# A transformer block with 32 experts on one core: second passes while the weights are on chip, a split float32r scatter, and half of the hidden rows earlier

### What is the reference?

```
logits = h @ w_router + b_router                     # 256 x 32
top_v, top_i = top_k(logits, 4); gates = softmax(top_v)
for each expert e and each token that chose it:
    u = x @ w_mlp1[e] + b_mlp1[e]                    # 1024 -> 2048
    x_glu = minimum(u[0::2], 7); x_lin = clip(u[1::2], -7, 7)
    a = x_glu * sigmoid(1.702 * x_glu) * (x_lin + 1)
    y[token] += gate * (a @ w_mlp2[e] + b_mlp2[e])   # 1024 -> 1024
```

### What does the change do?

An expert's passes follow one another. PE reads from the list how many passes an expert has (one or more) and how many came earlier, and repeats the same pass in a loop while the slots keep the weights; SP frees a slot only when the expert's last pass has used it; the passes over reloaded weights are gone. The list now has an entry for every pass (up to 48), and DVE, ACT and SP read it from the start. DVE's and ACT's loops run over all passes.

In the scatter the selection is plain (0 or 1) and float32r. The row is weighed by its gate, which two new products of one column bring to the places, and split into two float32r parts, the first written by ACT, the second by DVE; both are scattered, so a pass has eight products of float32r in place of four of float32. Both tiles of the scatter stand behind the turn of half 0.

In the last piece of the first matrix the products of half 0 come first and raise a semaphore of their own, on which DVE starts.

The gates' turn and the second bias move behind the last pass; the sums are first cleared by four products with zeros. POOL clears the new float32r tiles once.

```diff
+MAXP = E + S * TOPK // CAP
+LISTED = MAXP + 4
...
         def fill(e, j, slot):
...
+            def passes_to(e):
+                return sp.value_load(listi[0:1, bass.ds(e, 1)], min_val=1, max_val=MAXP)
+            def left_by(until, j):
+                sp.wait_ge(moe_used, until * N_MOE + (j + 1))
...
-            for g in range(N_MOE, 4 * N_MOE):
-                if g >= ALL:
-                    sp.wait_ge(weights_used, C_MOE + g - ALL + 1)
+            for g in range(N_MOE, ALL):
+                fill(g // N_MOE, g % N_MOE, g % ALL)
+            sp.wait_ge(r_dve, R_LIST)
+            for g in range(ALL, 4 * N_MOE):
+                held, j = divmod(g - ALL, N_MOE)
+                if g == ALL or j == 0:
+                    until = passes_to(held)
+                left_by(until, j)
                 fill(g // N_MOE, g % N_MOE, g % ALL)
...
-            n_over = sp.value_load(listi[0:1, 32:33], min_val=0, max_val=MAXOVER)
-            with sp.If(n_over > 0):
-                with sp.Fori(0, n_over) as i:
...
+            pool.memset(placesT[:].rearrange("p a b -> p (a b)").bitcast(U32), 0).then_inc(cleared, 1)
+            pool.wait_ge(sq_ready, TT + 4 * TT)
+            pool.memset(ys_both[:].rearrange("p a b -> p (a b)").bitcast(U32), 0).then_inc(cleared, 1)
...
+            def clear_sums():
+                for g in range(4):
+                    pe.matmul(PS[:, g, :], zeros[:], b1s[:, 0, :], start=True, stop=False, skip_group_check=True)
...
             def scatter(tiles, last=False):
                 for t in tiles:
-                    for h in range(2):
-                        mm = pe.matmul(PS[:, 2 * t + h, :], selgT[h * CAP:(h + 1) * CAP, t, :],
-                                       ys[h * CAP:(h + 1) * CAP, :], start=False, stop=last, skip_group_check=True)
+                    for part in range(2):
+                        for h in range(2):
+                            mm = pe.matmul(PS[:, 2 * t + h, :], placesT[h * CAP:(h + 1) * CAP, t, :],
+                                           ys_both[h * CAP:(h + 1) * CAP, part, :], start=False, stop=(last and part == 1),
+                                           skip_group_check=True)
...
-                    for k in range(2):
-                        for h in range(2):
-                            for c in range(2):
+                    order = [(k, h) for k in range(2) for h in range(2)] if j < 3 else [(k, h) for h in range(2) for k in range(2)]
+                    for k, h in order:
+                        for c in range(2):
...
+                        if j == 3 and (k, h) == (1, 0):
+                            mm.then_inc(s.first_half, 1)
                     mm.then_inc(s.used, 1)
-                    if opening and j == 1:
-                        turn_gates()
                 pe.wait_ge(s.sel, nth(2))
                 gather(s)
-                if opening:
-                    second_bias()
-                    keep_busy(4, 6)
-                else:
-                    pe.wait_ge(s.ys, nth(1))
-                    scatter((0,))
                 turn_hidden(0, 6)
-                if not opening:
-                    scatter((1,))
+                pe.wait_ge(s.ysl, nth(1))
+                scatter(range(TT))
...
+                for t in range(TT):
+                    mm = pe.matmul(PS[:, 5, S:S + 1], places2[:, t].rearrange("p a b -> p (a b)"), gate_col[:, t:t + 1],
+                                   start=(t == 0), stop=(t == TT - 1))
                 mm.then_inc(s.selps, 1)
...
-            for r in range(4):
-                expert_pass(main, first_chunk(r), lambda c: r + c, opening=(r == 0))
+            def passes_of(e):
+                earlier = pe.value_load(listi[0:1, bass.ds(e - 1, 1)], min_val=0, max_val=MAXP)
+                n = pe.value_load(listi[0:1, bass.ds(e + PASSES_OF, 1)], min_val=1, max_val=MAXB)
+                return earlier, n
+            n_first = pe.alloc_register("n_first")
+            pe.reg_mov(n_first, 1)
+            with pe.Fori(0, n_first) as k:
+                expert_pass(main, first_chunk(0), lambda c: k + c)
+                pe.wait_ge(r_dve, R_LIST)
+                pe.reg_load(n_first, listi[0:1, PASSES_OF:PASSES_OF + 1])
+            for r in range(1, 4):
+                earlier, n = passes_of(r)
+                with pe.Fori(0, n) as k:
+                    expert_pass(main, first_chunk(r), lambda c: earlier + k + c)
             with pe.Fori(0, E // 4 - 1) as i:
                 for r in range(4):
-                    expert_pass(main, later_chunk(i, r), lambda c: i * 4 + (4 + r + c))
...
+                    earlier, n = passes_of(i * 4 + (4 + r))
+                    with pe.Fori(0, n) as k:
+                        expert_pass(main, later_chunk(i, r), lambda c: earlier + k + c)
+            total = pe.value_load(listi[0:1, E - 1:E], min_val=E, max_val=MAXP)
+            pe.wait_ge(main.selt, total)
+            turn_gates()
+            pe.wait_ge(main.xst, total + 1)
+            pe.wait_ge(gates_sb, 1)
+            second_bias()
+            pe.wait_ge(main.ysl, total + 1)
             for t in range(TT):
                 scatter((t,), last=True).then_inc(acc_done, 1)
...
-                act.activation(selgT.rearrange("p a b -> p (a b)"), PS[:, 5, 0:S], ACT.Copy).then_inc(s.selt, 1)
+                act.activation(gate_of_place, PS[:, 5, S:S + 1], ACT.Copy).then_inc(s.gates, 1)
+                act.activation(placesT[:].rearrange("p a b -> p (a b)"), PS[:, 5, 0:S], ACT.Copy).then_inc(s.selt, 1)
+                act.wait_ge(s.gates, i + 1)
                 act.wait_ge(s.used, i * N_MOE + (s.used0 + N_MOE))
-                act.activation(ys, PS[:, 6, :], ACT.Copy).then_inc(s.ys, 1)
+                act.activation(ys_both[:, 0, :], PS[:, 6, :], ACT.Copy, scale=gate_of_place).then_inc(s.ys, 1)
...
+            for q in range(4):
+                part = slice(q * (LISTED // 4), (q + 1) * (LISTED // 4))
+                over_e = lambda v: v.unsqueeze(1).to_broadcast([1, LISTED // 4, E])
+                link(dve.tensor_tensor(grid, over_e(cum), iota[0:1, part].unsqueeze(2).to_broadcast([1, LISTED // 4, E]), ALU.is_le))
+                link(dve.tensor_reduce(listf[:, 0, part], grid, AX.X, ALU.add))
+                link(dve.tensor_tensor(grid, grid, over_e(nb), ALU.mult))
+                link(dve.tensor_reduce(listf[:, 1, part], grid, AX.X, ALU.add))
...
-                    dve.tensor_scalar(selg[:, t], places.unsqueeze(1).to_broadcast([P, 2, CAP]), rk[:, t, bass.ds(e, 1)],
-                                      G[:, t, bass.ds(e, 1)], ALU.is_equal, ALU.mult)
+                    dve.tensor_scalar(places2[:, t], places.unsqueeze(1).to_broadcast([P, 2, CAP]), rk[:, t, bass.ds(e, 1)],
+                                      None, ALU.is_equal)
+                    dve.tensor_copy(gate_col[:, t:t + 1], G[:, t, bass.ds(e, 1)])
...
-                dve.wait_ge(s.used, i * N_MOE + (s.used0 + 4))
+                dve.wait_ge(s.first_half, i + 1)
                 for h in range(2):
+                    if h:
+                        dve.wait_ge(s.used, i * N_MOE + (s.used0 + 4))
...
+                dve.wait_ge(s.ys, i + 1)
+                dve.scalar_tensor_tensor(out=ys_both[:, 1, :], in0=PS[:, 6, :], scalar=gate_of_place,
+                                         in1=ys_both[:, 0, :].bitcast(F32), op0=ALU.mult, op1=ALU.subtract).then_inc(s.ysl, 1)
...
+                e = dve.value_load(listi[0:1, bass.ds(i + OF_PASS, 1)], min_val=0, max_val=last)
+                first = dve.value_load(listi[0:1, bass.ds(i + FIRST_OF, 1)], min_val=0, max_val=S - CAP)
...
+            total = dve.value_load(listi[0:1, E - 1:E], min_val=E, max_val=MAXP)
+            with dve.Fori(0, total) as i:
+                expert_pass(main, i, *listed(i, E - 1), *listed(i + 1, E))
...
-            dve.wait_ge(weights_used, C_FFN1 - N_MOE + 4)
-            dve.wait_ge(over_used, n_over * N_MOE + 4)
+            dve.wait_ge(moe_used, total * N_MOE + 4)
             dve.wait_ge(*landing(C_FFN1))
             dve.tensor_copy(w_hi[:, 0, :], raw(C_FFN1)).then_inc(hi_ready, 1)
             low(C_FFN1)
```

More of the change, by code:

```diff
@@ L44 @@
 MAXB = S // CAP
-MAXOVER = S * TOPK // CAP
+MAXP = E + S * TOPK // CAP
+LISTED = MAXP + 4
+PASSES_OF = E
+OF_PASS = 2 * E
+FIRST_OF = OF_PASS + LISTED
+TOTAL = FIRST_OF + LISTED
 LIMIT, ALPHA = 7.0, 1.702
@@ L84, in build @@
         sb("mod_tail", [P, 4 * D])
-        gains = sb("gains", [P, 4, D])
+        with ExitStack() as vectors:
+            gains = vectors.enter_context(nc.sbuf_tensor("gains", [P, 4, D], F32))
+        ys_both = sb("ys_both", [P, 2, HALF], F32R)
+        sb("gains_tail", [P, 3 * D])
         ss = sb("ss", [P, TT])
@@ L95, in build @@
         restart = sb("restart", [P, 2 * S])
-        jgrid = sb("jgrid", [1, MAXOVER * E])
-        jgrid3 = jgrid[:].rearrange("p (j e) -> p j e", e=E)
+        full = sb("full", [1, E * MAXB])
+        full3 = full[:].rearrange("p (e b) -> p e b", b=MAXB)
```

(34 more changed lines are left out.)

137 lines of the change are left out of this document (47 added, 90 removed).

### What does the profiler show before the change?

One profiled execution on the slowest core, in us unless ns is written; L12 is line 12 of the kernel. 1 busy time (PEld: TensorE's weight loads), 2 busy tenths in 40 slices (PEclk: granted clock), 3 DMA queues, 4 the chain that ended last, 5 costly groups with the idle time before them and its releaser, 6 DMA issues.

```text
span 1724.8 us, 21692 instructions
## 1 busy us (share of the span) xinstructions
PE 1675.3 (97%) x8561; PEld 930.5 (54%) x8561; DVE 713.8 (41%) x1026; ACT 502.7 (29%) x717; POOL 22.7 (1%) x52
## 2 busy tenths in 40 slices
PE   7999999999999999999999999999999999999998
PEld 6767433333333333333333333348888797888886
DVE  3658421212121212121212121237666655767665
ACT  3545111111111111111111111124333533553333
POOL 1001000000000000000000000001000000000000
PEclk9999999999999999999999999999999999999999
DMA  9889999999999999999999999996555553455551
GB/s 342 319 322 343 398 423 429 427 427 429 427 429 428 429 428 427 430 428 429 428 429 428 429 429 428 428 397 211 195 195 177 194 190 122 148 177 188 195 184 60
DMA packets 119875, 575.42 MB, mean 334 GB/s; under 512 B 7393, under 2 KB 67873, under 8 KB 88337
## 3 DMA queue, kind: packets, MB, share of 16 engines
q1 hardware_dynamic: 117312, 565.80, 82.0%
q0 software_dynamic: 2448, 8.89, 1.6%
q10 hardware_dynamic: 64, 0.02, 0.0%
HBM read 573.63 MB, written 1.05 MB: 333 GB/s over the span
## 4 chain that ended last, share of the span: by engine, by line
PE 80%; DMA 8%; DVE 8%; issue 2%; ACT 2%; DVEq 0%; ACTq 0%; SPq 0%
PE PS L1085 25%; PE PS L1072 12%; PE PS L1181 9%; PE PS L695 7%; PE PS L1211 7%; DMA ring<-in_w_mlp 5%; PE PS L1184 4%; PE PS L732 2%; PE PS L1066 2%; DMA mod<-in_w_mlp 2%; PE PS L1038 2%; DVE scr L2198 1%; PE PS L1055 1%; DVE scr L2201 1%; DVE scr L2204 1%
## 5 line engine op out<-in xcount | busy, mean ns | idle before, releaser
L1085 PE MATMUL PS<-ring,scr 128*64 128x512 f32 x1664 | 382.9, 613 | 2.8 <-DMA ring<-in_w_mlp 2.8
L1085 PEld LDWEIGHTS PS<-ring,scr 128*64 128x64 f32 x1664 | 115.1, 134 | 254.0 <-issue 244.9
L1670 ACT ACTIVATE w_hi<-ring 128x2048 fp32r<-128x2048 f32 x90 | 172.4, 1916 | 232.8 <-PE PS L1184 129.3
L2228 DVE TENSOR_TENSOR w_lo<-ring,w_hi 128x2048 fp32r<-128x2048 f32 x90 | 206.0, 2289 | 80.3 <-ACT w_hi L1670 79.1
L1072 PE MATMUL PS<-ring,scr 128*64 128x512 f32 x832 | 190.0, 598 | 0.6 <-ACT scr L1610 0.6
L2186 DVE TENSOR_SCALAR scr<-iota,scr 128x128 f32<-128x128 f32 (+1 forms) x68 | 20.5, 344 | 402.0 <-PE PS L1085 401.5
L2197 DVE TENSOR_SCALAR scr<-PS 64x512 f32<-64x512 f32 x68 | 46.4, 682 | 329.0 <-PE PS L1085 327.8
L1606 ACT ACTIVATE scr<-scr 64x512 f32<-64x512 f32 x68 | 42.4, 623 | 476.8 <-DVE scr L2197 476.8
L1181 PE MATMUL PS<-HT_both,w_hi 128*128 128x512 f32 x640 | 159.9, 392 | 0.0
L1181 PEld LDWEIGHTS PS<-HT_both,w_hi 128*128 128x128 f32 x640 | 116.2, 189 | 21.6
L1072 PEld LDWEIGHTS PS<-ring,scr 128*64 128x64 f32 x832 | 55.2, 136 | 113.0 <-issue 113.0
(11 more groups left out here) (370 smaller groups left out, 1971.5 us busy)
## 6 DMA issues: line engine op xcount, KB each, us to landing
ring<-in_w_mlp SPq DMA_DIRECT2D x156, 2048.0 KB, 22.8
mod<-in_w_mlp SPq DMA_DIRECT2D x24, 2048.0 KB, 23.2
ring<-in_w_ada SPq DMA_DIRECT2D x24, 1024.0 KB, 7.8
HT<-in_w_mlp SPq DMA_DIRECT2D x24, 1024.0 KB, 19.9
gains<-in_w_mlp SPq DMA_DIRECT2D x24, 1024.0 KB, 22.2
ring<-in_ffn_w_gate SPq DMA_DIRECT2D x22, 1024.0 KB, 5.2
ring<-in_ffn_w_up SPq DMA_DIRECT2D x22, 1024.0 KB, 5.2
ring<-in_ffn_w_down SPq DMA_DIRECT2D x22, 1024.0 KB, 4.8
```

What stands on the lines that cost most here:

```text
L1085: mm = pe.matmul(PS[c * CAP:(c + 1) * CAP, 4 + h, :], xsT[:, 2 * (j % 2) + k, j // 2, :], w[2 * k + h][:, c, :], start=False, stop=(j == 3 ...
L1670: act.activation(w_hi[:, at % PAIRS, :], raw(n), ACT.Copy).then_inc(hi_ready, 1)
L2228: dve.tensor_tensor(w_lo[:, at % PAIRS, :], raw(n), w_hi[:, at % PAIRS, :].bitcast(F32), ALU.subtract).then_inc(lo_ready, 1)
```

### How fast was the old version?

| | us |
|---|---|
| median of 3 runs (1723.29 to 1723.7) | 1723.55 |
| profiled execution: span | 1724.8 |
| PE busy in it | 1675.3 (97%) |
| PEld busy | 930.5 (54%) |
| DVE busy | 713.8 (41%) |
| ACT busy | 502.7 (29%) |
| POOL busy | 22.7 (1%) |

### Did it help?

Change in run time: -1.7%.

The changed kernel takes 1694.78 us (median of 4 runs, 1694.27 to 1694.91) against 1723.62 for the kernel before, run on the same chip: 28.8 us less, ratio 0.9828 (95% interval 0.9817 to 0.9840). The profiled execution took 1694.91 us, with a span of 1693.2. PE is busy 1651.0 us of it (98%), DVE 747.0, ACT 513.0, and the DMA engines moved 550.23 MB.

What follows compares the result with a forecast made beforehand. PE was taken to bound 26 passes and weights the rest. 179.7 + 0.5 + 34 x 27.8 ends the stage 32.0 us earlier; 2.2 lost behind it leaves -29.8, from the 1723.55 median 1694 us; range 1685 to 1712.

Steps and rivals of the forecast that it cites:

- The bound: Expert stage: PE sets the time for 26 passes, the weights for the rest, 0.77 us a pass apart.
- PE's pass, 27.8: Expert stage: PE's pass falls from 28.60 to 27.8 us, summed over its parts.
- Rival A: Scatter: float32r row halves do not overlap, 2.00 us for 1.05; 1726 us, no change; chance 0.07.
- The halves: First matrix's last piece: half 0 ends 1.81 us earlier, so the first turn directly follows the gather.
- Rival D: Hidden rows: half 0's signal comes with the whole, 1.47 us a pass lost; 1744 us; chance 0.04.
- Does the lead last: Weights after a repeat: a 23 us lead loses 1.57 a pass over 13 passes, 20.4; it just lasts, both times.
- rival B: Expert stage: a shorter pass exhausts the weights' lead, so the weights end it; 1685 us at 27.4; chance 0.10.
- The start: First pass: the longer list makes PE's gather wait, 0.5 us taken, ends 0 and 3.
- Expert borders: PE's two register loads and loop at each of 32 experts: 0 taken, 2.1 us each if nothing hides them.
- rival C: PE's sequencer stalls at 32 expert borders; gain gone from 0.93 us each, 1758 us at 2; chance 0.07.
- The end: Behind the last pass: DVE's new row operation delays splitting the next stage's weights; 2.2 us lost, between 1.3 and 3.1.

Runs made afterwards that it cites:

- 4: Kernel before with only the repeats' reloads left out, its old pass kept: 1722.56 us, ratio 0.9985 to the kernel before.
- 3: Changed kernel with repeats' pieces loaded again, PE's passes written out, four-slot shift at pass 5: 1743.23 us, ratio 1.0102 to the kernel before.
- 11: Changed kernel with repeats' pieces loaded again, PE's passes written out, four-slot shift at pass 26: 1737.36 us, ratio 1.0071 to the kernel before.
- run 5: Changed kernel with the first matrix's last piece in old order, DVE starting when both halves are done: 1739.43 us, ratio 1.0092 to the kernel before.
- 6: Changed kernel with the scatter in f32 at its new place: 1714.66 us, ratio 0.9949 to the kernel before.
- 8: Changed kernel loading only half of each weight piece from the fifth expert on: 1689.94 us, ratio 0.9800 to the kernel before.
- 2: Changed kernel with six more PE register loads per expert border, which did not run: 1694.41 us, ratio 0.9821 to the kernel before.
- run 12: Changed kernel with 24 more PE register loads per expert border, which did not run: 1695.02 us, ratio 0.9825 to the kernel before.
- Run 9: Changed kernel with DVE's first pass taken out of its loop: 1691.08 us, ratio 0.9810 to the kernel before.
- run 1: Changed kernel with PE's 34 passes written out with constants, without register loads or loops: 1698.21 us, ratio 0.9843 to the kernel before.

### Where the prediction was right and where not, point by point

The time (1694 for 1694.78) is right for its main reason, two resources of which each allows little without the other. That it came within 0.8 us is luck: PE's pass was priced too long, the lead and the start too cheaply.

*The bound.* Two resources 0.77 us a pass apart: shown by 4 (repeats alone, 2 us) and by 3 and 11 (shorter pass alone, no gain).

*PE's pass, 27.8:* 27.555. Turn and scatter 1.60 for 1.70, the transpositions 1.42 for 1.52, gate products 0.44 for 0.48. From before to after, by runs 5 and 6 and the timelines: wait for DVE -0.35, place of the scatter -0.25, float32r -0.79, transpositions -0.10, gate products +0.44; 28.60 becomes 27.55. Rival A falls: the row halves overlap, with the eight products in about 1.2 us. The gate products' records take 0.11 us each, near the 0.12 of the row of 32 columns; left out, they free 0.34. The estimate by the Trainium skill (TensorEngine Tiling (Array Packing), Instruction Overhead) had 0.1 us for all four.

*The halves:* the turn starts without a wait. Rival D priced their failure at 1.47 us a pass; taken out, they cost 1.46.

*Does the lead last:* this step failed. "It just lasts, both times" rested on a lead of 23 us and on 13 x 1.57 = 20.4 lost. The trace gives both at an expert's fourth piece. Expert 4's was issued at 298.70 and landed 8.9 us later, at 307.6; PE wanted it at 329.5 (its first matrix starts at 318.65, and three quarters of 14.45 lie before the piece): a lead of 21.9. Expert 17's, 78 pieces later, landed at 691.70, so that the weights took 4.92 us a piece, 29.55 a pass, and PE at 27.555 loses 2.0 in each of the 13 passes: 26 of 21.9, 4 us short. PE waited 4.1 us before expert 17's repeat and 2.8 before the end. That is rival B's mechanism, at a pass between its 27.4 and the 27.65 at which I had the lead just last. In the sum, 34 x 0.245 = 8.3 us gained in the pass, 6.9 given to the weights; 8 shows that nothing else was lost to them.

*The start:* this term was mis-sized: 0.5, with an end of 3, for 3.6 in the profiled execution and 3.0 in those of runs 2 and 12. I let DVE go on to the first selection in some 2 us with its loads; from the list to the selection it took 5.4 (188.24 to 193.65), 4.26 of them before its first operation. So the gather waited 1.93 us and the turn 0.38. The other 0.6 go with a lower granted clock (the gather took 2.46 for 1.89), which was not foreseen and which runs 2 and 12 don't have. Run 9's first pass is 3.0 to 3.7 us shorter, at 27.49.

*Expert borders:* 0, and rival C falls with run 1. The 0.2 us that the prediction cites is in the Trainium skill (Runtime: NRT & Kernel Launch, Terms and Instruction fetch mechanics) the figure for a register loaded from HBM; unhidden it would have made 1707. Here the list lies on chip; a load takes 0.30 us, and none is on PE's path.

*The end:* 1.9 for 2.2. DVE's operation behind the last scatter started 5.06 after the last pass, as forecast (5.05).

Pass, lead, start and end nearly cancel: -8.3 + 6.9 + 3.1 - 0.3 = +1.4 on 28.8.

### What carries over to other kernels?

When two resources are within a few per cent of each other, price a change by what the other one allows, and a relief of one alone at nearly nothing: 58.8 us of loads and over 1 us of PE in each pass were each worth about nothing, and 28.8 us together. When the margin of a buffer is computed as "just lasts", the size of the pass to a tenth of a microsecond decides it, so the forecast belongs on both sides of it. Work that an engine does once ahead of a loop, register loads and the entry included, stands on the path when another engine waits for the loop's first result; taking DVE's first pass out of its loop made PE's first pass 3.0 to 3.7 us shorter.

### What was not expected of the hardware?

Written-out passes were 3.4 to 3.8 us slower than a loop with register loads, with 27 more packets of instructions on DMA engines that the weights kept full. Here the loops were the better choice; whether the fetches are the cause is open.

PE's granted clock fell at the start of the stage: 0.75 from 193 to 197, right behind the 1.93 us that PE waited, 0.65 for two more microseconds in which it was busy throughout (its levels are 1.2 and 2.4 GHz), then 1.00. The waits alone don't bring it about: run 12 has them too (1.90 and 0.91) and stays at 1.00. Run 9, without the waits, is at 1.00 as well. In run 5, whose PE waits 1.40 us in every pass, the clock stayed at 1.00 for some thirty passes and was 0.94 in the last three. What decides it is not shown here.
